# Expert weights laid out for 4 KB runs, four loads in flight, and extra matmuls in the router's pauses

## What was changed

Four things change. Gate and up weights are loaded with partition p holding rows 8p to 8p+7 of the matrix (it held rows p, 128+p, ...), so one partition's share of a load is four rows in one run of 4 KB for each matrix (it was four runs of 1 KB). The splits then read a slot in another order, and the product that makes `h2` on GpSimd writes its columns in the matching order, with a stride of 128 elements. The number of weight loads in flight goes from two to four. SyncE's loop is unrolled, so that its waits are on constants. After each of the three groups of matmuls of the router TensorE gets 4, 5 and 4 unused matmuls of 128x512 float32. The branch for experts with over 128 tokens is changed in the same way as the loads (left out here).

```diff
--- before.py
+++ after.py
 NSA_SLOPES = [2.0 ** (-8.0 * (h + 1) / NSA_H) for h in range(NSA_H)]
 MOBA_SLOPES = [2.0 ** (-8.0 * (h + 1) / MOBA_H) for h in range(MOBA_H)]
 NRAW, NSPLIT = 3, 3
-IN_FLIGHT = 2
+IN_FLIGHT = 4
 MRAW, MSPLIT = 12, 4
 NPROB, NPROBT, NSUM = 3, 3, 6
 FIRST_M = 1
...
         def hidden_use(r, i):
             return 3 * NE - 1 if is_last(r, i) else 3 * r + 4 + 12 * i
 
+        def holds_down(r, i, k):
+
+            return (r >= 1 and k in (4, 5)) or (is_last(r, i) and k >= 6)
+
+        def raw_piece(r, i, k):
+
+            m = pc_mod(r, k)
+            flat, h = mraw[m // 2 % MRAW], m % 2
+            if holds_down(r, i, k):
+                return flat[:, 1024 * h:1024 * h + 1024]
+            return flat.rearrange("p (j k n) -> p j k n", j=2, n=EH)[:, :, 2 * h:2 * h + 2, :]
+
+        def part_piece(part, r, i, k):
+
+            flat = part[:, pc_mod(r, k) % MSPLIT, :]
+            return flat if holds_down(r, i, k) else flat.rearrange("p (k j n) -> p j k n", k=2, j=2)
+
         def use_bank(n0):
             return tp_bank[n0 % 2]
 
...
 
             def gate_up(e, half, n):
 
-                dst = mraw[n].rearrange("p (k n) -> p k n", n=2 * EH)
+                dst = mraw[n].rearrange("p (j k n) -> p j k n", j=2, n=EH)
                 for j, w in enumerate((w_exp_gate, w_exp_up)):
-                    src = w[0, bass.ds(e, 1)].rearrange("a (k p) n -> p (a k) n", p=P)
-                    sp.dma_start(dst[:, :, EH * j:EH * j + EH], src[:, 4 * half:4 * half + 4, :]
-                                 ).then_inc(e_landed[n], 16)
+                    src = w[0, bass.ds(e, 1)].rearrange("a (p k) n -> p (a k) n", p=P)
+                    sp.dma_start(dst[:, j, :, :], src[:, 4 * half:4 * half + 4, :]).then_inc(e_landed[n], 16)
 
             def down(e, n):
                 src = w_exp_down[0, bass.ds(e, 1)].rearrange("a (k p) n -> p (a k) n", p=P)
...
                         sp.wait_ge(h2_out, 16 * NB)
                         sp.wait_ge(xg_in[1], 16)
 
-                    if l0 + 12 * first >= IN_FLIGHT:
-                        sp.wait_ge(e_landed[(l0 - IN_FLIGHT) % MRAW], 32 * ((l0 - IN_FLIGHT) // MRAW + 1) + 32 * i)
+                    ld = l0 + 12 * i - IN_FLIGHT
+                    if ld >= 0:
+                        sp.wait_ge(e_landed[ld % MRAW], 32 * (ld // MRAW + 1))
                     if k < 2:
                         gate_up(expert(r, i), k, l0 % MRAW)
                     else:
...
             gate_up(0, 1, 1)
             for r in range(1, 5):
                 load_round(r, 0, 0)
-            with sp.Fori(1, NE // 4 - 1) as i:
+            for i in range(1, NE // 4 - 1):
                 for r in range(1, 5):
                     load_round(r, i, 1)
             for r in range(1, 4):
...
                 for i in range(NB):
                     pool.wait_ge(x1_ready, NB * half + i + 1)
                     cs = slice(512 * half, 512 * half + 512)
-                    pool.tensor_tensor(h2[:, i, cs], x1[:, i, cs], gffn[:, cs], ALU.mult).then_inc(gained, 1)
+
+                    turned = h2[:, i, :].rearrange("p (k q) -> p q k", k=KC)[:, 64 * half:64 * half + 64, :]
+                    pool.tensor_tensor(turned, x1[:, i, cs].rearrange("p (q k) -> p q k", k=KC),
+                                       gffn[:, cs].rearrange("p (q k) -> p q k", k=KC), ALU.mult).then_inc(gained, 1)
 
             pool.wait_ge(ids_ready, 1)
             pool.wait_ge(h2_out, 16 * NB)
...
                 act.wait_ge(e_landed[m // 2 % MRAW], 32 * (m // (2 * MRAW) + 1) + 32 * i)
                 if m >= MSPLIT:
                     act.wait_ge(e_used, pc_no(r, i, k) - MSPLIT + 1)
-                act.activation(m_hi[:, m % MSPLIT, :], mraw[m // 2 % MRAW][:, 1024 * (m % 2):1024 * (m % 2) + 1024],
-                               ACT.Copy).then_inc(e_hi, 1)
+                act.activation(part_piece(m_hi, r, i, k), raw_piece(r, i, k), ACT.Copy).then_inc(e_hi, 1)
 
             def rows_hi(r, i):
 
...
             def split_lo(r, i, k):
                 m = pc_mod(r, k)
                 dve.wait_ge(e_hi, pc_no(r, i, k) + 1)
-                dve.tensor_tensor(m_lo[:, m % MSPLIT, :], mraw[m // 2 % MRAW][:, 1024 * (m % 2):1024 * (m % 2) + 1024],
-                                  m_hi[:, m % MSPLIT, :].bitcast(F32), ALU.subtract).then_inc(e_lo, 1)
+                dve.tensor_tensor(part_piece(m_lo, r, i, k), raw_piece(r, i, k), part_piece(m_hi, r, i, k).bitcast(F32),
+                                  ALU.subtract).then_inc(e_lo, 1)
 
 
             dve.wait_ge(fsq_done, 2 * NB)
...
                                   stop=True).then_inc(o_done, 1)
 
 
+            def fill_time(n):
+
+                for _ in range(n):
+                    pe.matmul(bank[6][:, :], ident[:, :], zeros[:, :], start=True, stop=True)
+
             pe.wait_ge(lgT_ready, 1)
             n = NG + NE
             for i in range(NB):
                 ins = pe.transpose(bank[3][:, n * i:n * i + n], lgT[:, P * i:P * i + P], ident[0:n, 0:n])
             ins.then_inc(lgT_done, 1)
+            fill_time(4)
 
             pe.wait_ge(sel_ready, 1)
             for i in range(NB):
...
                 ins = pe.matmul(bank[1][:, NB * NE:NB * NE + NE], ones[:, :], selb[:, NE * j:NE * j + NE],
                                 start=(j == 0), stop=(j == NB - 1))
             ins.then_inc(pos_mm, 1)
+            fill_time(5)
 
             pe.wait_ge(onehot_ready, 5)
             for n in range(2 * NB):
...
                 ins = pe.matmul(bank[7][:, 0:NT], in_lane[:, NB + n, :], second[:, n, :], start=False,
                                 stop=(n == NB - 1))
             ins.then_inc(dst_mm, 1)
+            fill_time(4)
 
 
             def turn_rows(r, i):
```

More of the change, by code:

```diff
@@ L711, in _ @@
                     for half in range(2):
-                        dst = mraw[half].rearrange("p (k n) -> p k n", n=2 * EH)
+                        dst = mraw[half].rearrange("p (j k n) -> p j k n", j=2, n=EH)
                         for m, w in enumerate((w_exp_gate, w_exp_up)):
-                            src = w[0, bass.ds(e, 1)].rearrange("a (k p) n -> p (a k) n", p=P)
-                            sp.dma_start(dst[:, :, EH * m:EH * m + EH], src[:, 4 * half:4 * half + 4, :]
-                                         ).then_inc(v_in, 16)
+                            src = w[0, bass.ds(e, 1)].rearrange("a (p k) n -> p (a k) n", p=P)
+                            sp.dma_start(dst[:, m, :, :], src[:, 4 * half:4 * half + 4, :]).then_inc(v_in, 16)
                     src = w_exp_down[0, bass.ds(e, 1)].rearrange("a (k p) n -> p (a k) n", p=P)
@@ L2075, in _ @@
                         ins = pe.matmul(bank[0][:, :], h2T[:, 0, P * k:P * k + P],
-                                        mraw[k // 4].rearrange("p (k n) -> p k n", n=2 * EH)[:, k % 4, :],
+                                        mraw[k // 4].rearrange("p (j k n) -> p k j n", j=2, n=EH)[:, k % 4, :, :],
                                         start=(k == 0), stop=(k == KC - 1))
```

## The program it belongs to

```python
h = rmsnorm(x, norm_ffn_g)                       # 512 x 1024
grp = softmax(h @ w_route_grp + b)               # 4 groups, the best one is taken
exp = softmax((h @ w_route_exp + b).reshape(-1, 4, 4))
combine = one_hot(argmax(grp)) * grp * top2_of_4_normalised(exp)
for e in range(16):                              # w_exp_gate, w_exp_up: 16 x 1024 x 256
    a, u = h @ w_exp_gate[e], h @ w_exp_up[e]
    hid = silu(a) * u * combine[:, e]
    out += hid @ w_exp_down[e]                   # 16 x 256 x 1024
x = x + out; return rmsnorm(x, final_norm_g)
```

## Where the time went without the edit

| what | value |
|---|---|
| measured time | 763.28 us median of 3 (761.14 to 763.36) |
| the profiled execution | 761.04 us, span 759.3 us |
| PE busy | 673.0 us (89%) |
| DVE busy | 424.0 us (56%) |
| ACT busy | 362.2 us (48%) |
| DMA packets | 86356, of which 72740 under 2 KB; 110.56 MB |

### Profiler output for the unedited kernel

How to read it: one execution, slowest core, us unless ns; L and a number is a source line. 1 busy time by engine, 2 the same in 40 slices (tenths; PEclk the granted TensorE clock), 3 DMA queues, 4 the chain that set the end, 5 groups by cost and what they waited for, 6 DMA issues and landing times.

```text
span 759.3 us, 10049 instructions
## 1 busy us (share of the span) xinstructions
PE 673.0 (89%) x3401; PEld 539.5 (71%) x3405; DVE 424.0 (56%) x852; ACT 362.2 (48%) x612; POOL 110.0 (14%) x120
## 2 busy tenths in 40 slices
PE   2999988999999999999999999999629999999800
PEld 1786866866878888887888788786328888888600
DVE  4513755732435565545544344541577999999736
ACT  5333554521334343433434222531528999998714
POOL 6300000000000000002210112240221222221112
PEclk9999999999899999999999999999959999999965
DMA  8432310053211130212203131447749999999662
GB/s 279 99 111 56 112 55 1 2 166 123 85 57 56 40 115 1 84 56 78 62 1 98 56 100 56 164 166 253 259 142 353 330 333 316 323 338 330 219 237 113
DMA packets 86356, 110.56 MB, mean 146 GB/s; under 512 B 10177, under 2 KB 72740, under 8 KB 86308
## 3 DMA queue, kind: packets, MB, share of 16 engines
q1 hardware_dynamic: 80960, 99.40, 39.4%
q0 software_dynamic: 4608, 8.40, 3.1%
q10 hardware_dynamic: 740, 2.15, 0.7%
HBM read 105.73 MB, written 12.58 MB: 156 GB/s over the span
## 4 chain that ended last, share of the span: by engine, by line
PE 70%; DMA 16%; DVE 7%; ACT 3%; issue 3%; SPq 1%; DVEq 0%; POOLq 0%; ACTq 0%
PE bank L1677 17%; PE bank L1679 16%; PE bank L1678 16%; PE bank L1810 5%; DMA raw_c<-in_w_exp_up 5%; DMA raw_a<-in_w_exp_up 4%; PE bank L1783 3%; PE bank L1798 3%; DMA raw_b<-in_w_exp_down 3%; PE bank L1890 2%; DMA raw<-in_w_exp_down 2%; DVE m_lo L1443 1%; DVE x L1643 1%; PE bank L1819 1%; DMA xm<-in_x 1%
## 5 line engine op out<-in xcount | busy, mean ns | idle before, releaser
L1677 PE MATMUL bank<-hT_hi,w_hi 128*128 128x512 f32 (+1 forms) x384 | 155.1, 404 | 0.7 <-DVE w_lo L1326 0.6
L1679 PE MATMUL bank<-hT_hi,w_lo 128*128 128x512 f32 (+1 forms) x384 | 151.1, 394 | 0.0
L1678 PE MATMUL bank<-hT_lo,w_hi 128*128 128x512 f32 (+1 forms) x384 | 150.9, 393 | 0.0
L1326 DVE TENSOR_TENSOR w_lo<-raw,w_hi 128x1024 fp32r<-128x1024 f32 (+2 forms) x68 | 81.3, 1196 | 121.7 <-ACT w_hi L974 121.5
L974 ACT ACTIVATE w_hi<-raw 128x1024 fp32r<-128x1024 f32 (+2 forms) x68 | 67.2, 989 | 44.8 <-PE bank L1679 37.5
L1677 PEld LDWEIGHTS bank<-hT_hi,w_hi 128*128 128x128 f32 (+1 forms) x384 | 72.2, 188 | 17.2 <-DVE w_lo L1326 1.0
L1679 PEld LDWEIGHTS bank<-hT_hi,w_lo 128*128 128x128 f32 (+1 forms) x384 | 72.1, 188 | 16.6
L1678 PEld LDWEIGHTS bank<-hT_lo,w_hi 128*128 128x128 f32 (+1 forms) x384 | 72.4, 188 | 14.8
L998 ACT ACTIVATE prob<-prob,negmax 128x128 f32<-128x128 f32 (+1 forms) x80 | 44.9, 561 | 68.1 <-DVE negmax L1285 67.7
L1285 DVE CUSTOM_DVE_ANT_0 prob<-bank,master 128x128 f32<-128x128 f32 (+1 forms) x80 | 39.1, 489 | 62.1 <-PE bank L1779 22.7
L788 POOL TENSOR_SCALAR master<-dist 128x512 f32<-128x512 f32 x10 | 14.9, 1494 | 329.9 <-DVE negmax L1285 329.9
(11 more groups left out here) (319 smaller groups left out, 1290.1 us busy)
## 6 DMA issues: line engine op xcount, KB each, us to landing
raw<-in_w_in SPq DMA_DIRECT2D x22, 1024.0 KB, 6.2
raw_c<-in_w_exp_down SPq DMA_DIRECT2D x10, 512.0 KB, 6.4
raw<-in_w_exp_gate SPq DMA_DIRECT2D x9, 512.0 KB, 5.1
raw<-in_w_exp_up SPq DMA_DIRECT2D x9, 512.0 KB, 6.6
raw<-in_cmp_w SPq DMA_DIRECT2D x4, 1024.0 KB, 5.4
raw<-in_w_out SPq DMA_DIRECT2D x4, 1024.0 KB, 5.0
raw_a<-in_w_exp_gate SPq DMA_DIRECT2D x8, 512.0 KB, 4.9
raw_a<-in_w_exp_up SPq DMA_DIRECT2D x8, 512.0 KB, 7.0
```

Source lines behind the costliest of these rows:

```text
L1326: dve.tensor_tensor(piece_split(w_lo, a), piece_raw(a), piece_split(w_hi, a).bitcast(F32), ALU.subtract).then_inc(lo_done, 1)
L1677: pe.matmul(out_, a_hi, b_hi, start=start, stop=False)
L1678: pe.matmul(out_, a_hi, b_lo, start=False, stop=False)
L1679: return pe.matmul(out_, a_lo, b_hi, start=False, stop=stop)
```

## Measured

Run time stayed within half a per cent, down by 0.46%.

The changed kernel takes 757.71 us (median of eight executions, 756.22 to 759.33). The kernel before, run beside it, takes 760.99 us (759.28 to 763.36). The ratio is 0.9954, with a 95% interval from 0.9937 to 0.9971: 0.0046 x 760.99 = 3.5 us less. The forecast was 758.0 us, against a base of 763.28 us that later executions put lower.

What follows compares the result with a forecast made beforehand. TensorE was taken as the limit in the expert rounds. The clock's 3.8 us plus the weight stream's 1.5 us gave 5.3 us off the 763.28 us base, or 758.0 us, range 755.0 to 762.0 us.

Steps and rivals of the forecast that it cites:

- the faster weight stream: Last expert rounds, 700 to 720 us: faster loads return about 1.5 us of TensorE's 2.3 us idle time.
- The clock: Router's pauses and first expert: unused matmuls keep TensorE's clock up, returning 3.5 us, and perhaps 0.3 us in router groups.
- What the forecast said of the two together: Router and expert rounds: the clock's gain lies on the path and is kept only because weights come faster.
- The cost of an unused matmul: Router's pauses on TensorE: about 0.44 us each at full clock, 0.99 at half; five end inside 6.23 us.
- the pause of 6.23 us: TensorE's pause in the router, ahead of the matmuls that list the tokens; five unused matmuls were to fit inside.
- The splits in their new order: Expert rounds: expected to cost what they did; VectorE, busy 18.42 us of 20, could bear some 5% more.
- what the forecast feared most: GpSimd's strided product takes several times as long, first gather some 5 us late, clock falls: about 767 us; slower: 0.10.

## Review

### Why the time was right and its parts were not

**The total.** The forecast of 758.0 us was met by 757.71 us. The gain forecast was 5.3 us from 763.28; the gain measured is about 3.5 us from a base of 760.99 us. That the two times agree within 0.3 us is luck: a base 2.3 us too high and a gain 1.8 us too large cancelled.

**The main cause is the number of weight loads in flight.** The forecast gave the faster weight stream only 1.5 us, a part of the 2.3 us for which the one trace had TensorE idle at the end. This is the step that failed, and in two ways. The first is the reading of that trace: 1.74 of the 2.3 us were the last expert's own chain, which stands in every trace, and 0.55 us a wait for weights. The second is that the idle time of one execution, of 761.04 us, was taken for that of all. The runs show more than twice the 1.5 us. With the unused matmuls taken out the change still gives a ratio of 0.9955 (759.26 us beside 762.36), about 3.4 us, and with two loads in flight in place of four, all else as changed, it gives 0.9983 (761.46 us). With runs of 1 KB and the unused matmuls, two in flight give 1.0001 (762.65 us) and four 0.9940 (757.91 us). The unrolled loop of SyncE isn't the cause: the kernel at 0.9983 has it too.

**The spread points the same way.** Single executions of the kernel before lie anywhere from 757.7 to 766.6 us. The three kernels with two loads in flight that were timed in 10 or 12 executions each spread over 6.3 to 7.1 us, the four with four in flight, timed in 7 to 12, over 2.1 to 4.3 us. The standard deviation is 1.6 to 2.1 us in all six sets of executions with two in flight, and 0.7 to 1.3 us in the four with four. In traces with two, the rounds took 147.7, 148.9, 152.4 and 155.3 us, in the four with four 147.7 to 148.1. That the unchanged kernel's median execution waits for weights in the same way is argued from this; its two traces are of executions of 761.04 and 757.73 us, where the medians of the larger sets were 762.01 to 762.40 us, and their rounds are 1.2 us and 0.1 us longer than the shortest.

**Why the waits come last.** A round of 9.32 us uses three loads of 1 MB, which is 338 GB/s of weights alone, an estimate from these two numbers. The four traces with two loads in flight moved 323 to 337 GB/s in all from 568 to 708 us, gathers included. So the 12 slots filled ahead are used up bit by bit, and in the two kernels with two in flight and unused matmuls nearly every round takes 9.32 us until 673 us or later, and only the last ones wait.

**How the stream became faster.** With runs of 4 KB two loads in flight move 313 GB/s from 580 to 600 us and four 404 GB/s; with 1 KB runs two move 327 to 341 and four 362 GB/s. So the gain in bandwidth came with the loads in flight, and the longer runs added to it only then. The Trainium skill, in *DMA: Bandwidth & Descriptors*, section Bandwidth, puts the ceiling of the fabric through which DMA reaches SBUF at 435 GB/s; the 404 GB/s of this trace lie below it. But the kernel with four in flight, 1 KB runs and the unused matmuls has a ratio of 0.9940 and TensorE has no waits for weights in its rounds, so the longer runs bring bandwidth that TensorE, at 9.32 us a round, doesn't need. Nothing here shows a gain of theirs: with two in flight, the matmuls and the 4 KB runs give 0.9983 [0.9963, 1.0003], and the matmuls without those runs 1.0001 [0.9978, 1.0024].

**The clock.** The forecast gave it 3.8 us, the larger term. The mechanism is there, and its size was put too high. Traces show the first 12 expert matmuls at 0.23 us each where the clock held and at 0.43 us where it fell, and the stretch from the mixers' last matmul to the second expert's rows shortened from 36.3 to 36.7 us to between 33.5 and 35.7 us, 0.7 to 2.9 us and 1.9 us on average. But the clock still falls in some pauses, in other places from one execution to the next: in the changed kernel's trace it is 0.50 again from 566 to 571 us. The Trainium skill says in *TensorE: Matmul & The Clock Gate*, section What's actually happening, that the array runs at either 1.2 or 2.4 GHz depending on how busy it was; the granted clock of 0.50 and 1.00 in the rows agrees. In the times the matmuls' part isn't resolved: with four loads in flight the ratios are 0.9955 without them and 0.9954, 0.9940 and 0.9938 in three kernels with them, with intervals of about 0.002 each way.

**What the forecast said of the two together** held: the clock's gain can be kept only if weights come faster. The unused matmuls alone shorten the stretch ahead of the rounds by 1.7 us and end at 1.0001 of the time before, with 2.9 us of waits for weights between 687 and 709 us and rounds that are 4.7 us longer than the shortest.

**Smaller steps.** The cost of an unused matmul was put at 0.44 us from transposes of the same number of columns; it is 0.92 us at the full clock (3.70 us for four): each stands in the trace as two entries of 512 columns, of some 0.46 us. Five took 4.54 us where the clock held. Where it fell for a part of them they took 6.24 us and just filled the pause of 6.23 us, where 4.95 us were forecast for half the clock throughout. The splits in their new order cost the same (1217 ns against 1216), and the strided product on GpSimd too (1297 ns against 1286), so the normed rows `h2` didn't reach the gathers late, which was what the forecast feared most.

### What to carry to other kernels

When a stage has its engine at full use and its loads just in time, look at the spread of the execution times before trusting the idle time in one trace, and take out of that idle time what every trace has: here the standard deviation was 1.6 to 2.1 us with two loads in flight and 0.7 to 1.3 us with four. Compare what a stage uses (338 GB/s here) with what its stream moves (323 to 337): a small shortfall shows only when the buffers filled ahead are empty. Two gains can need each other: an earlier start is lost if the stream behind it ends at the same time, so try each part alone before crediting it. Filler work that keeps the clock up has to be sized in the filler's own time at both clock levels, because it grows if the clock falls anyway (eight transposes took 0.87 us at the full clock and 1.98 us at half).

### What was not expected of the hardware

- The clock fell in different pauses in kernels with the same filler: at about 551.5 us and again at about 565 us in the changed kernel, at about 567 us in the one with the unused matmuls alone, and at 560 us with two loads in flight. In the last, and in the kernel with more unused matmuls, it fell while unused matmuls were running.
- With 1 KB runs and four loads in flight some of SyncE's issues take long (4.43 us for one, 3.34 us for the last four together); with 1 KB runs and two in flight, and with 4 KB runs and four, the last four take 1.76 and 1.75 us and the shortest single ones 0.37 and 0.33 us.
- The part of the program that is the same in all these kernels, up to the mixers' last matmul, ended between 534.12 and 536.77 us in eight traces, a spread of 2.65 us, not much smaller than the gain of 3.5 us.
